# Group layer norm by two-scalar instructions, a buffer of its own for the last x block, and redrawn order lists, in a streaming-encoder block on eight cores

### What does this kernel compute?

```python
D_MODEL, BATCH, SEQ, CHUNK, SGU_CHUNK, Q_BLOCK = 1024, 8, 4096, 64, 128, 128   # 8 heads x 64, 8 groups x 64
h = rmsnorm(x, norm_g)
q, k, v, z_a, u_b, v_b, z_b, g_a, g_b = split(h @ w_in)      # 7 of width 512, 2 of width 1024
# stick-breaking attention, per block of queries:
    z = einsum('bhqd,bhkd->bhqk', qb * scale, kb)
    before = s_idx < t_idx
    log_keep = where(before, log_sigmoid(-z), 0.0)
    log_stick = cumsum(log_keep, axis=3, reverse=True) - log_keep
    w = where(before, exp(log_sigmoid(z) + log_stick), 0.0)
    o = einsum('bhqk,bhkd->bhqd', w, vb)
y_a = o * silu(z_a)
# spatial gating: v = gelu(v_b), u = gelu(u_b), both in 8 groups of 64 channels
    mu = mean(v, axis=-1); var = mean(square(v - mu), axis=-1)
    vn = (v - mu) * rsqrt(var + EPS) * ln_g + ln_b
    mixed = einsum('gts,bnsgc->bntgc', masked(w_s), vn) + b_s   # chunks of 128 tokens
y_b = u * mixed * silu(z_b)
merged = sigmoid(g_a) * (y_a @ w_up_a) + sigmoid(g_b) * (y_b @ w_up_b)
out = rmsnorm(x + merged @ w_out, final_norm_g)
```

### What does the change do?

Three things are changed. The layer norm of v subtracted the mean from a 128 x 512 block in one instruction and multiplied by the inverse deviation in a second, each with a column of `st` spread over 64 channels; now eight instructions of 128 x 64, one for each group, do both with two per-partition scalars, and only the last of them signals. Block 31 of x has a buffer of its own (`xend`) that is requested after the second up projection of the last tile (`pa` 1), once the last gate projection is done; the block's last product is made in two halves of 512 columns, and each half is stored by SyncE's queue and not by GpSimd's. All four order lists are redrawn (the first line of each is shown). One wait is new in stage A: the product `hb` of blocks 2 and 3 waits for the transposes of blocks 0 and 1.

```diff
--- before.py
+++ after.py
@@ -31,50 +31,50 @@
 
 
 PE_ORDER = unpacked(
-    "15fafaf2a5faf3a2fa3f3afa8fa5f2a26fa6fa6faf5a5fa2fa3fafaof2afaf2a2fa2f2a2f2a2f2a2f2aoafa3fof2a2fofa3f"
...
+    "17f2a2f2a2f2a5f2a2f2a3f2a6f2a5f2a18fa14fa7f2af2af2a4fafa3fa2f2a2fafafaoafafafafafaf2a2faf2aoa5fo2f2a"
...
 ACT_ORDER = unpacked(
-    "2re4r3e3aeraeae4aer3a4ea3eaerer2e2aer4er3eaear2e8ar4ae5a2e2aeae2ar2a2e2ae4ae3a2eae2ar4ae6aear2ar5ae2"
...
+    "4r2erere2ae2aeaereae2are2a2e2a2e2a2e2r4eara3er4eaear2e13a2e2ar2a2e4aeaearar2aeae3a2eaeae4ae4ae3ar6ar"
...
 DVE_ORDER = unpacked(
-    "6re4r3e3r2ere2r2ererpep2eprerpr2e2repep2r2pr3er3erpre9repe4p2exrperpxyepr3pere2pexyxe3pyxeyxprerex2r"
...
+    "6re3re2rer3e2repe2prpep2r3er2pere3r2ererpererpererepepr2epre8r3e2pexpxrxrx2pyreperpe2pepype2reypxeyr"
...
 SP_ORDER = unpacked(
-    "22fq4fq4fdfdfdq4fyfqfdzdfd2fqy5fdqz2dydfy4fyzf2zfdq6f2d7fdqfyqfqz3d2yfdzd4fd5fdz5fy3fdfq3f4d5f2dfyd4"
...
+    "23fqfqfd3fd4fdfq4fq2fdfqy2fdydfz3fdq2yfqfqdfdzd2fyzfd5f2dfdz7fdfdydq2fdzyfyfdqd4fd4fz3fzfqd2fd3fz2d6"
...
 BY_VECTOR = ()
 
 
@@ -189,6 +189,7 @@
     sga = [uview(58 * KB + KB * i, KB, F16) for i in range(2)]
     sgb = [uview(60 * KB + KB * i, KB, F16) for i in range(2)]
     tm = [uview(62 * KB + KB * i, KB, F16) for i in range(4)]
+    xend = uview(32 * KB, 4 * KB, F32)
     lsq = [uview(28 * KB + 2 * KB * i, 2 * KB, F32) for i in range(2)]
     zsx = [uview(72 * KB + KB * i, KB, F16) for i in range(2)]
     ya3f = uview(70 * KB, 4 * KB, BF16)
@@ -229,6 +230,7 @@
         sem("d_wv"), sem("a_g"), sem("v_z"), sem("v_za"), sem("a_ge"), sem("a_sz"), sem("v_gs"), sem("a_lsq"), sem("v_ln"),
         sem("g_vr"))
     a_za, a_sx = sem("a_za"), sem("a_sx")
+    d_xe, d_oe = sem("d_xe"), sem("d_oe")
     v_yb, v_m, v_os, a_os, g_or, v_fin = sem("v_yb"), sem("v_m"), sem("v_os"), sem("a_os"), sem("g_or"), sem("v_fin")
 
 
@@ -559,7 +561,10 @@
                     yield 1
                     sp_hT(e, t + 1)
                     yield 1
-                if kind == "o" and m == 3:
+                if t == NT - 1 and kind == "pa" and m == 1:
+                    sp_xr(e, NB - 1)
+                    yield 1
+                if t < NT - 1 and kind == "o" and m == 3:
                     sp_xr(e, 4 * t + 3)
                     yield 1
                 if kind == "o" and m == 7 and t + 1 < NT:
@@ -587,10 +592,20 @@
             e.wait_ge(t_f, NO[last] + 1)
         e.dma_start(out=wp[i % 3][:, 0:n], in_=w_s[k][:, 0:n]).then_inc(d_w[i % 3], 16)
 
+    def xrow(blk):
+
+        return xend if blk == NB - 1 else xr[blk % 3]
+
+    def xrow_landed(blk):
+
+        return (d_xe, 16) if blk == NB - 1 else (d_xr[blk % 3], 16 * (blk // 3 + 1))
+
     def sp_xr(e, blk):
-        if blk >= 3:
+        if blk == NB - 1:
+            e.wait_ge(t_f, NO["gb", NT - 1, 7] + 1)
+        elif blk >= 3:
             e.wait_ge(d_out[blk % 3], 16 * (blk // 3))
-        e.dma_start(out=xr[blk % 3], in_=x_d[blk * 128:(blk + 1) * 128, :]).then_inc(d_xr[blk % 3], 16)
+        e.dma_start(out=xrow(blk), in_=x_d[blk * 128:(blk + 1) * 128, :]).then_inc(xrow_landed(blk)[0], 16)
 
     def sp_q(e):
 
@@ -635,8 +650,13 @@
 
     def sp_main(e):
         follow(SP_ORDER, f=sp_fill(e), q=sp_q(e), z=sp_za(e), d=sp_dv(e), y=sp_y(e))
+        for h in range(2):
+            c = slice(h * 512, h * 512 + 512)
+            e.wait_ge(v_fin, NB + h)
+            e.dma_start(out=out_d[(NB - 1) * 128:NB * 128, c], in_=xend[:, c]).then_inc(d_oe, 16)
+        e.wait_ge(d_oe, 32)
         for i in range(3):
-            e.wait_ge(d_out[i], 16 * ((NB + 2 - i) // 3))
+            e.wait_ge(d_out[i], 16 * ((NB + 1 - i) // 3))
 
 
     def pe_setup(e):
@@ -994,7 +1014,7 @@
         emptied(e, "o", t, 2 * b + 1)
         if blk >= 2:
             e.wait_ge(a_os, blk - 1)
-        e.activation(out=dump[b % 2], in_=xr[blk % 3], func=AF.Square, accum_out=c_os(blk)).then_inc(a_os, 1)
+        e.activation(out=dump[b % 2], in_=xrow(blk), func=AF.Square, accum_out=c_os(blk)).then_inc(a_os, 1)
 
     def act_sig(e, k):
         if slot(k) == 0 and k < NRING:
@@ -1048,8 +1068,8 @@
 
     LN = {}
     for x in (("s1", 0), ("s1", 1), ("s1", 2), ("s1", 3), ("s2", 0), ("s2", 1), ("mu", 0), ("qq", 0), ("va", 0), ("vr", 0),
-              ("s2", 2), ("s2", 3), ("mu", 2), ("qq", 2), ("va", 2), ("vr", 2), ("c", 0), ("vn", 0), ("c", 1), ("vn", 1),
-              ("c", 2), ("vn", 2), ("c", 3), ("vn", 3)):
+              ("s2", 2), ("s2", 3), ("mu", 2), ("qq", 2), ("va", 2), ("vr", 2), ("vn", 0), ("vn", 1),
+              ("vn", 2), ("vn", 3)):
         LN[x] = len(LN) + 1
     NLN = len(LN)
 
@@ -1126,6 +1146,8 @@
                 if a == 0:
                     e.wait_ge(d_g1, 16)
                 e.wait_ge(g_rs, a + 1)
+                if 2 <= a < 4:
+                    filled(e, "T", a - 2, 0)
                 e.scalar_tensor_tensor(out=hb1[a % 2], in0=x1buf(a), scalar=c_rs(a), in1=gf, op0=ALU.mult,
                                        op1=ALU.mult).then_inc(v_hb, 1)
                 yield 1
@@ -1251,8 +1273,8 @@
             e.tensor_tensor(out=tm[(2 * m + h) % 4], in0=bank(*x), in1=gate(g), op=ALU.mult).then_inc(v_f, 1)
         else:
             b, hf = m // 2, m % 2
-            e.wait_ge(d_xr[(4 * a + b) % 3], 16 * ((4 * a + b) // 3 + 1))
-            xh = xr[(4 * a + b) % 3][:, hf * 512:(hf + 1) * 512]
+            e.wait_ge(*xrow_landed(4 * a + b))
+            xh = xrow(4 * a + b)[:, hf * 512:(hf + 1) * 512]
             filled(e, *x)
             e.tensor_tensor(out=xh, in0=bank(*x), in1=xh, op=ALU.add).then_inc(v_f, 1)
 
@@ -1297,24 +1319,16 @@
         e.tensor_scalar(out=c_vr(b, 2), in0=c_vr(b, 2), scalar1=EPS, scalar2=None, op0=ALU.add).then_inc(v_ln, 1)
         yield 1
 
-    def ln_c(e, t, b):
+    def ln_cvn(e, t, b):
 
         e.wait_ge(v_ln, NLN * t + LN["mu", b // 2 * 2])
-        e.tensor_tensor(out=g8(xv[b]), in0=g8(xv[b]), in1=c_s1(b).unsqueeze(2).to_broadcast([128, 8, 64]),
-                        op=ALU.subtract).then_inc(v_ln, 1)
-        yield 1
-
-    def ln_cvn(e, t, b):
-        yield from ln_c(e, t, b)
-        yield from ln_vn(e, t, b)
-
-    def ln_vn(e, t, b):
-        e.wait_ge(g_vr, 2 * t + b // 2 + 1)
-        e.wait_ge(v_ln, NLN * t + LN["c", b])
         if b == 0 and t > 0:
             e.wait_ge(a_os, 4 * t)
-        e.tensor_tensor(out=g8(vn3[:, b, :]), in0=g8(xv[b]), in1=c_vr(b).unsqueeze(2).to_broadcast([128, 8, 64]),
-                        op=ALU.mult).then_inc(v_ln, 1)
+        e.wait_ge(g_vr, 2 * t + b // 2 + 1)
+        for g in range(8):
+            ins = e.tensor_scalar(out=vn3[:, b, 64 * g:64 * g + 64], in0=xv[b][:, 64 * g:64 * g + 64],
+                                  scalar1=c_s1(b)[:, g:g + 1], scalar2=c_vr(b)[:, g:g + 1], op0=ALU.subtract, op1=ALU.mult)
+        ins.then_inc(v_ln, 1)
         yield 1
 
     def dve_add(e, t, oc):
@@ -1333,8 +1347,14 @@
         e.wait_ge(g_or, blk + 1)
         if blk == 0:
             e.wait_ge(d_fg, 16)
-        e.scalar_tensor_tensor(out=xr[blk % 3], in0=xr[blk % 3], scalar=c_or(blk), in1=gf, op0=ALU.mult,
-                               op1=ALU.mult).then_inc(v_fin, 1)
+        if blk == NB - 1:
+            for h in range(2):
+                c = slice(h * 512, h * 512 + 512)
+                e.scalar_tensor_tensor(out=xend[:, c], in0=xend[:, c], scalar=c_or(blk), in1=gf[:, c], op0=ALU.mult,
+                                       op1=ALU.mult).then_inc(v_fin, 1)
+        else:
+            e.scalar_tensor_tensor(out=xrow(blk), in0=xrow(blk), scalar=c_or(blk), in1=gf, op0=ALU.mult,
+                                   op1=ALU.mult).then_inc(v_fin, 1)
         yield 1
 
     def dve_pr(e, k):
@@ -1426,6 +1446,8 @@
                 blk = 4 * t + b
                 e.wait_ge(v_os, blk + 1)
                 e.tensor_tensor(out=c_or(blk), in0=c_or(blk), in1=nh[:, 0:1], op=ALU.pow).then_inc(g_or, 1)
+                if blk == NB - 1:
+                    break
                 e.wait_ge(v_fin, blk + 1)
                 e.dma_start(out=out_d[blk * 128:(blk + 1) * 128, :], in_=xr[blk % 3]).then_inc(d_out[blk % 3], 16)
```

More of the change, by code:

```diff
@@ L33 @@
 PE_ORDER = unpacked(
-    "15fafaf2a5faf3a2fa3f3afa8fa5f2a26fa6fa6faf5a5fa2fa3fafaof2afaf2a2fa2f2a2f2a2f2a2f2aoafa3fof2a2fofa3f"
[L35 to L47, removed]
-ACT_ORDER = unpacked(
-    "2re4r3e3aeraeae4aer3a4ea3eaerer2e2aer4er3eaear2e8ar4ae5a2e2aeae2ar2a2e2ae4ae3a2eae2ar4ae6aear2ar5ae2"
[L50 to L57, removed]
@@ L58 @@
-DVE_ORDER = unpacked(
-    "6re4r3e3r2ere2r2ererpep2eprerpr2e2repep2r2pr3er3erpre9repe4p2exrperpxyepr3pere2pexyxe3pyxeyxprerex2r"
[L60 to L72, removed]
@@ new lines @@
+    "17f2a2f2a2f2a5f2a2f2a3f2a6f2a5f2a18fa14fa7f2af2af2a4fafa3fa2f2a2fafafaoafafafafafaf2a2faf2aoa5fo2f2a"
+    "3faoa2fafao2afafafaf4ao2a2f2aoa5f2a4fafa3faoa2f2a3f2a3fa2f2a2o2a4f2a2f2a3fao2afaf2a2f2a2fao5f2a4fafa"
+    "5f2a2f2a2o2a4fo2a2f2a3f2a3f2a3f2a2o2a2f2a3f2a2f2a8fa11fofa4fa3fa2f2a2fo2a2o2a2f2a3f2a2f2a3f2a2of2a6f"
```

(44 more changed lines are left out.)

### What did one profiled run look like?

The page is one execution under the profiler, slowest core; times in us unless marked ns, Lnnn a source line. Parts: engine busy times, 40 slices in busy tenths (PEclk is TensorE's granted clock), DMA queues, the critical chain, the costliest instruction groups (busy, mean ns, idle before and its releaser), DMA issues.

```text
span 1374.9 us, 26136 instructions; the slowest of 8 cores (1361.0 to 1374.9 us)
## 1 busy us (share of the span) xinstructions
PE 1291.5 (94%) x7399; PEld 550.9 (40%) x7399; DVE 1114.6 (81%) x1522; ACT 1083.3 (79%) x1342; POOL 150.6 (11%) x153
## 2 busy tenths in 40 slices
PE   2899999899999999999999999999999999899996
PEld 1344434344444344344434433444444444343442
DVE  2355777668877978998988899899899999899985
ACT  2648998789879888988978988788778879787931
POOL 2101011111100002100110110130031002001201
PEclk9999999999999999999999999999999999999998
DMA  9658587877555446445554743454455454436652
GB/s 212 150 130 176 115 174 161 168 161 160 138 177 169 142 147 227 157 124 187 189 172 146 239 143 127 168 194 152 154 201 179 115 205 167 153 115 226 210 190 107
DMA packets 85050, 227.74 MB, mean 166 GB/s; under 512 B 9136, under 2 KB 50096, under 8 KB 77744
## 3 DMA queue, kind: packets, MB, share of 16 engines
q1 hardware_dynamic: 75408, 193.57, 43.9%
q0 software_dynamic: 9504, 32.51, 12.1%
HBM read 201.01 MB, written 52.30 MB: 184 GB/s over the span
## 4 chain that ended last, share of the span: by engine, by line
PE 81%; ACT 6%; issue 5%; DMA 5%; DVE 2%; SPq 0%; POOL 0%; ACTq 0%; DVEq 0%; POOLq 0%
PE ps L727 15%; PE lp L793 12%; PE ps L680 9%; PE ps L828 9%; PE ps L750 8%; PE ps L760 8%; PE ps L720 8%; DMA U<-x 5%; PE ps L714 4%; PE ps L683 4%; ACT ring L1009 3%; PE lp L809 2%; PE lp L799 2%; PE ps L663 1%; ACT L L1019 1%
## 5 line engine op out<-in xcount | busy, mean ns | idle before, releaser
L1009 ACT ACTIVATE ring<-lp 128x1024 f16<-128x1024 f32 x576 | 564.1, 1027 | 98.2 <-PE lp L793 72.6
L1347 DVE TENSOR_TENSOR ring<-ring 128x1024 f16<-128x1024 f16 x516 | 352.2, 686 | 34.1 <-DVE ring L1347 25.1
L1355 DVE TENSOR_TENSOR ring<-ring,X 128x4096 f16<-128x4096 f16 x144 | 327.6, 2284 | 15.1 <-ACT X L1025 14.9
L727 PE MATMUL ps<-U 128*128 128x512 bf16 x1024 | 243.7, 380 | 0.2
L793 PE MATMUL lp<-q,kT 64*128 64x512 bf16 x1152 | 214.2, 410 | 25.6 <-ACT ring L1009 21.6
L680 PE MATMUL ps<-U 128*128 128x512 bf16 x768 | 185.0, 388 | 13.6 <-ACT kT L875 7.1
L828 PE MATMUL ps<-ring,dvr 128*64 128x512 f16 x1152 | 145.5, 383 | 0.5 <-DVE za L1370 0.2
L727 PEld LDWEIGHTS ps<-U 128*128 128x128 bf16 x1024 | 93.0, 98 | 127.5 <-issue 27.6
L793 PEld LDWEIGHTS lp<-q,kT 64*128 64x128 bf16 x1152 | 75.4, 137 | 170.8 <-issue 165.6
L750 PE MATMUL ps<-U 128*128 128x512 bf16 x512 | 123.1, 380 | 0.6 <-DVE U L1270 0.5
L760 PE MATMUL ps<-U 128*128 128x512 bf16 x512 | 118.4, 380 | 1.0 <-DVE U L1323 1.0
(11 more groups left out here) (89 smaller groups left out, 1328.6 us busy)
## 6 DMA issues: line engine op xcount, KB each, us to landing
U<-w_s SPq DMA_DIRECT2D x64, 768.0 KB, 4.8
U<-w_s SPq DMA_DIRECT2D x42, 1024.0 KB, 6.5
U<-x SPq DMA_DIRECT2D x60, 512.0 KB, 6.6
dvr<-dv_s SPq DMA_DIRECT2D x144, 128.0 KB, 5.0
out<-U POOLq DMA_DIRECT2D x32, 512.0 KB, 3.6
hT_s<-U SPq DMA_DIRECT2D x8, 1024.0 KB, 10.4
U<-hT_s SPq DMA_DIRECT2D x8, 1024.0 KB, 8.8
w_s<-wr POOLq DMA_DIRECT2D x16, 384.0 KB, 9.6
```

Of the source, the lines that this page charges most:

```text
L727: ins = e.matmul(ps, lhsT=w[:, o + c * 128:o + (c + 1) * 128], rhs=hT3[:, c, :], start=(c == 0), stop=(c == 7))
L1009: e.activation(out=ring[:, slot(k), :], in_=ZP[TICK["z", k] % 2], func=AF.Sigmoid, scale=-0.125).then_inc(a_sig, 1)
L1347: e.tensor_tensor(out=ring[:, slot(k), :], in0=ring[:, slot(k - 1), :], in1=ring[:, slot(k), :], op=ALU.mult).then_inc(v_pr, 1)
L1355: e.tensor_tensor(out=ring[:, k:k + 4, :], in0=ring[:, k:k + 4, :], in1=Xb[s % NX].unsqueeze(1).to_broadcast([128, 4, 1024]), op=ALU.mult) ...
```

### How fast was the old version?

| | |
|---|---|
| median of 3 runs | 1376.38 us (1376.3 to 1376.91) |
| the profiled execution, its own time | 1376.49 us |
| its span in the trace, slowest core (core 0) | 1374.9 us; the eight cores 1361.0 to 1374.9 us |
| PE (TensorE matmul) busy | 1291.5 us, 94% |
| DVE (VectorE) busy | 1114.6 us, 81% |
| ACT (ScalarE) busy | 1083.3 us, 79% |
| POOL (GpSimd) busy | 150.6 us, 11% |
| DMA | 227.74 MB, mean 166 GB/s |

### What was predicted before the run?

The prediction took TensorE to bound the kernel (busy 94% of the span, idle 83 us). From 1376.4 us it took 4 us for the end and 1 us for the lists, 0 for the norm: 1371.4 us, range 1365 to 1378.

### Faster or slower?

Run time went up by 1.1%.

The changed kernel takes 1391.05 us (median of 5 runs, 1390.03 us the fastest) against 1376.38 us before: a ratio of 1.0107, 95% interval 1.009 to 1.0125. It is slower. The forecast was 1371.4 us and a range up to 1378 us.

What follows compares the result with a forecast made beforehand.

Steps and rivals of the forecast that it cites:

- The norm, counted as zero: Layer norm on VectorE: eight instructions take 1.2 to 1.7 us a block against 1.37 us; effect on the time 0.
- The redrawn lists, taken as 1 us of gain with 4 us of scatter: Start and middle of the kernel: new order lists could move idle time either way; 1 us gain, some 4 us scatter.
- The strongest way to slower: Attention ring: score products ahead of late-freed slots, sigmoid waits grow 7 us to 1379.5 us; slower by over 0.2%: 0.12.
- The end, 4 us of gain forecast: Last block's addition, norm and store: early x and half-block stores take 4 us off the path that sets the end.
- the early load of the last x block: End of the kernel: with x there early, the last addition follows TensorE's last product at once; about 3 us off.
- the stores: End of the kernel: two half-block stores on SyncE's queue replace one whole block from GpSimd; estimated 1 us off.

### Why was the prediction wrong?

**The main cause.** The kernel became slower because its norm of one block holds VectorE for 1.65 us, eight instructions started every 0.206 us, and the redrawn lists put TensorE's spatial gating products close behind that norm. TensorE waited for it for 18.3 us in seven tiles where it had not waited before, and ran at half clock behind the longer waits: the clock granted to core 0 fell from 0.990 to 0.985 of full speed, 7 us of the span. Put in one after the other, in this order and by medians, the new end gave 3.9 us (not clear of the noise), the new lists with the two old spread products lost 8.3 us, and the eight instructions in them lost 10.3 us: 14.7 us in all, where 5 us of gain were forecast. With the same lists and the same end the time was 1352.96 us with one norm instruction a block, 1358.7 us with four, 1380.77 us with the two old spread products, and 1391.05 us with the eight (the kernels with one and with four instructions used one group's mean and deviation for other groups too, and computed all else). With the old lists and the old end it was 1376.66 us with one instruction, 1376.31 us with the spread products and 1384.91 us with eight.

**The norm, counted as zero: the step that failed.** The forecast sized the eight instructions at 1.2 to 1.7 us a block, and 1.65 us is in that range. It then counted VectorE's added work as nothing in the time, because VectorE was only 81% busy and no wait of TensorE for the norm stood in the list of before. Both facts were true and neither carried the conclusion. The share is an average over the span; in the stage of the norm VectorE runs from step to step with no gap (562.70 to 566.34 us in the changed kernel). And a wait of zero says nothing of the slack behind it: in the tile of before that was read closely, the fourth block's norm ended at 575.65 us and the gating started at 576.94 us, 1.3 us later, and eight instructions in the old lists used that up: in the same tile the four norms, from the first start to the last end, took 11.3 us in place of 9.8 us, and TensorE waited for 0.31 us. Over the whole kernel it then waited 5.1 us in seven waits, and the time was 8.6 us longer. (In that kernel the norm also stood a step earlier in VectorE's list, where the subtraction had been; with one instruction in that place the time was that of before.) In the new lists the eight instructions cost 10.3 us against the spread products.

**The redrawn lists, taken as 1 us of gain with 4 us of scatter: mis-sized and of the wrong sign.** With the spread products and the new end they gave 1380.77 us, against 1372.44 us for the old lists with the same norm and end: 8.3 us of loss. With one norm instruction they gave 1352.96 us and the old lists 1376.66 us, 23.7 us less by the medians, some 5 us of it from the new end, which only the first of the two had. They are worth a great deal or cost time, depending on whether the norm's step is short or long, so what a part of the change gives or costs depends on which others are in. What they do well is the start: TensorE's first projection starts at 21.46 us in place of 29.42 us, and it was busy for 79.8 us of the first 100 us in place of 67.3 us. The middle took more than that back. The new lists come with one new wait at the start, for the transposes of the first two blocks; what it does by itself was not tried.

**The strongest way to slower was another one.** It was to be a growth of TensorE's waits for the attention stream's sigmoids, 21.6 us before, by a third; they fell to 15.0 us. It was priced at 1379.5 us, above the upper bound of 1378 us (1371.4 and 7 us more would be 1378.4 us). The way that came true was the norm, and in the new lists it cost 10.3 us against the two spread products.

**The end, 4 us of gain forecast: right in size, partly wrong in cause.** From TensorE's last product to the end of the span it was 13.7 us before and 8.7 us after. The forecast gave 3 us to the early load of the last x block and 1 us to the stores, the latter an estimate from no row of the trace. With the old lists the early load moved nothing: the two last additions still started 2.66 us after TensorE's last product, since the last product of the block before it stood ahead of them in VectorE's list, there as in the kernel before. It took the new list, which puts the last addition first, to use the buffer, 2.3 us. The last product and store in halves, on SyncE's queue, took 2.7 us off (7.4 us from the last product of VectorE to the end before, 4.7 us with the new end alone); the halves and the queue were not tried apart. By the run with the new end alone the whole kernel gained 0.1%, interval -0.29% to +0.08%, which isn't clear of the noise.

**What stays open.** What step time the new lists were drawn for isn't known; of the four measured points the upper ones rise by about 40 us for each us of the step (22.1 us from 0.89 to 1.4 us, 10.3 us from 1.4 to 1.65 us) and the lower ones by 10 us (5.7 us from 0.32 to 0.89 us), so the bend lies near 0.9 us, with no point at it. What each part of the new lists does wasn't tried either. With the spread products and the new end on both sides, the new lists gained 12.0 us in the first 100 us (TensorE busy for 79.3 and 67.3 us) and 2.0 us at the end and yet lost 8.3 us in all, so some 22 us went in the middle. The wait for the norm is 12.9 us of them and the clock 4.2 us (1378.4 x 0.012 less 1369.8 x 0.009). For the rest, TensorE waited 4.8 us for the attention stream's products on VectorE, with no such wait in the old lists, and 3.4 us in place of 0.5 us for VectorE's product behind the gating, and 4.3 us less for sigmoids; why wasn't tried.

### What carries over to other kernels?

Where the order of all engines is a fixed list, the price of a step is set by the slack of its consumer in that list (its slack is the time by which the step is done before its result is needed): read the time from the end of the step to the start of what uses it, in each stage, before counting an engine with 81% busy time as free. Before a wide instruction is split by group, multiply the start-to-start time of the narrow one by their number; here 8 x 0.206 us was more than the 2 x 0.6 us that it replaced (1.4 us where the second followed the first at once). And measure a step's time on the chip before the lists are redrawn around it: the same lists gave 23 us of gain with a step of 0.32 us and 15 us of loss with one of 1.65 us.

### What did the hardware show?

A two-scalar instruction on 16-bit data starts 0.206 us after the last one at 64 columns, 0.2225 us at 128 and 0.32 us at 512. That is about 0.19 us for each instruction and 0.25 ns for each column, so at 64 columns more than nine tenths are the fixed part. A product or subtraction of 512 columns with a spread operand is followed by the next instruction, where that doesn't wait for it, after 0.6 us, so two of them are 1.2 us and stay below eight small ones; where the second waited for the first, the two took 1.4 us. The Trainium skill, page "VectorE: DVE Perf Modes", section "The TRN2 errata — SBUF-src ops pay a fixed extra latency per instruction", says that a large tile pays the fixed cost once and many small tiles pay it each time, and advises tiles of at least 512 elements; the runs with one, four and eight instructions agree, at 0.32, 0.89 and 1.65 us for the same 512 columns. The forecast had taken the duration of a 128 x 16 instruction, 0.171 us, as the scale; a single 128 x 64 one lasts 0.29 us in the trace, but the next starts before it ends, and the start-to-start time is what counts.

TensorE's waits of about 3 us cost more than themselves: behind 3.20 us with TensorE busy for 0.36 us, the granted clock was 0.51 for 3.5 us. With the new lists the clock over the whole kernel was 0.995 where the norm made TensorE wait for nothing, and 0.985 where it did for 18.3 us (core 0).
